# Folding the modulation scale into the key and value weights of a decode step on eight cores

## The chip, the cores and the metric

The kernel is one launch on the 8 cores of one Trainium2 chip. Each core does a share of the prompt's rows and one of the eight sample sequences; the cores don't talk to each other. The time is that of the slowest core on the device, in microseconds (us), median of three runs.

## The reference, cut to what matters

One transformer layer with adaptive modulation, for 1024 prompt tokens and for 8 sample sequences of 8 tokens:

```python
sh_a, sc_a, g_a, sh_f, sc_f, g_f = split(silu(c) @ w_ada + b_ada, 6)     # vectors of 1024 features
z = rms(x) * (1 + sc_a) + sh_a            # rms(x) = x * rsqrt(mean(x*x) + 1e-6), one factor for each token
qa, ka, va, qr, kr, vr, gr = split(z @ w_in)
mix = concat(dilated_attention(qa, ka, va), retention(qr, kr, vr, gr))
x = x + g_a * (mix @ w_out)
x = x + g_f * (relu((rms(x) * (1 + sc_f) + sh_f) @ w_ff1) ** 2 @ w_ff2)
y = rms(x) * (1 + sc_l) + sh_l            # sh_l, sc_l from silu(c) @ w_ada_f + b_ada_f
```

Every core makes keys and values of 704 tokens for the attention and of all 1024 for the retention, and everything after that for its own 128 tokens and 8 sample rows.

## The kernel before, in words

The program is written out by hand for each engine, with semaphores between them; nothing is scheduled by a compiler. The engines are TensorE (PE), VectorE (DVE), ScalarE (ACT), GpSimd (POOL) and SyncE (SP), which only issues DMAs.

**Start.** SP issues eight loads of `x` (1032 tokens by 128 features each, block `k`), then the first two blocks of modulation weights and of key weights. ACT squares the eight blocks of `x`, DVE adds the squares, PE sums them over the partitions (L1229), ACT and DVE make the inverse norm of every token, and DVE and POOL multiply the eight blocks by it (L835, L508). Meanwhile PE makes the first halves of the scale `SC_A` and of the shift `SH_A`. A block of 512 modulation values is called a *mod*: `mod_products(m)` (L1243) multiplies a loaded block of 2 MB by the silu of `c` on PE, ACT copies the row (L592), `mod_turn(m)` (L1253) turns it into a column and DVE's `finish_mod` (L843, L850) adds the bias. Then `modulate` applies scale and shift to `x`.

**Splitting.** Products are made in two roundings: `z_high` and `z_low` (L612, L893) split the modulated `x`, `split_high` and `split_low` (L602, L877) split a block of weights `w_parts`, and three products (high by high, high by low, low by high) are summed.

**Key and value stage.** A *sub* is 256 columns of weights: `ka0`, `ka1`, `kr`, `va0`, `va1`, `vr0`, `vr1`. A *unit* is one sub for 128 tokens, 24 matmuls (L1277), or the 8 sample rows for one sub (`sample_products`, L1266). The six units of `ka0` and `ka1` are made together, feature block after feature block (L1297), as the blocks of `z` become ready; then come 39 units in the order of `UNITS`. PE writes into six banks in turn, ACT copies each unit out (L661).

**Mods in between.** Sixteen mods are needed. Two are loaded late. Of the other fourteen, nine are made by PE at places of the unit order (`MOD_AFTER`), and five (`ROW_MODS`) by DVE as eight sums of 1024 products each (`row_sums`, L868), spread over its own unit order by `ROW_AT`. Loads of mods alternate between two slots of SBUF: `load_mod(m)` waits until mod `m-2` has been used, on SP, where each wait holds back every load behind it.

DVE works through a list of its own: for each unit index `u` in turn the weight splits, the rotations of keys (`rope_keys`, `rotate_keys`), the sums of the sample rows (`sum_sample`) and the row sums. The order of the work on every engine is thus fixed by these lists.

After the last unit PE makes queries and gates for the own rows (`own`, L1336), then retention, attention, `w_out` (L1580 holds the first feed-forward matrix, L1621 the second) and the end.

Of the kernel before, what the change touches and what calls it, by code (L numbers as in the profile page):

```python
# [24 lines left out]
P = 128  # L25
# [38 lines left out]
MODS = [(SC_A, 0), (SH_A, 0), (SC_A, 1), (SH_A, 1)] + [(m, h) for m in (G_A, SC_F, SH_F, G_F, SC_L, SH_L) for h in (0, 1)]  # L64
HALF = D // 2
HK = K // 2

# [5 lines left out]
KV_BANKS = 6  # L73
# [10 lines left out]
UNITS = [(s, t) for s, name in enumerate(SUBS) if s == 0 or s >= WIDE for t in (range(AT) if "a" in name else (RT, *range(RT)))]  # L84
FIRST_UNIT = {s: [v for v, _ in UNITS].index(s) for s in range(len(SUBS)) if s == 0 or s >= WIDE}
DONE_AFTER = {s: sum(v <= s for v, _ in UNITS) for s in range(len(SUBS))}

SPLITS = [(0, 0, 2), (1, 0, 2), (0, 2, K), (1, 2, K), (2, 0, 4), (2, 4, 6), (2, 6, K)] + [(s, 0, K) for s in range(3, len(SUBS))]


def splits_until(s, k=K - 1):

    return next(n + 1 for n, (v, lo, hi) in enumerate(SPLITS) if v == s and lo <= k < hi)


GROUPS = 4
SAMPLE_UNITS = [u for u, (s, t) in enumerate(UNITS) if t == RT]
EARLY_MODS, LATE_MODS = 4, 2
# [7 lines left out]
ROW_AT = {first + n: (r, range(at * n, at * n + at)) for r, (first, at) in zip(range(1, len(ROW_MODS)), ((6, 8), (16, 2), (22, 2), (28, 2)))  # L106
          for n in range(ROW_SUMS // at)}
# [142 lines left out]
def program(nc, io):  # L250
    with ExitStack() as ctx:
# [8 lines left out]
        with ExitStack() as c:  # L260
# [8 lines left out]
        b_ada = held("b_ada", [P, 8 * K])  # L269
# [44 lines left out]
        raw_sub = lambda s: half2[s % 2].rearrange("p (k c) -> p k c", c=SUB)  # L314
# [45 lines left out]
        chunk = lambda s, cols: slot[s].rearrange("p (k c) -> p k c", c=cols)  # L360

# [4 lines left out]
        x_in = [sem(f"x_in{k}") for k in range(K)]  # L366
# [7 lines left out]
        (exp_c, c_ready, cleared, squared, summed, ss_made, v_ready, root_done, inv_ready, inv_pool, norm_v, norm_p, affine,  # L374
# [6 lines left out]
             "exp_c", "c_ready", "cleared", "squared", "summed", "ss_made", "v_ready", "root_done", "inv_ready", "inv_pool", "norm_v",  # L381
             "norm_p", "affine", "z_hi_done", "z_lo_done", "mod_mm", "mrow_ready", "mod_turned", "mod_done", "w_hi_done",
# [44 lines left out]
        def _(sp):  # L427
            for k in range(K):
                sp.dma_start(x[:, k, :], io["xT"][:, k, :]).then_inc(x_in[k], 16)

# [3 lines left out]
            def load_mod(m):  # L434

                if m >= 2:
                    sp.wait_ge(*mod_used(m - 2))
                sp.dma_start(slot[m % 2], io["w_mod"][m]).then_inc(mod_in[m % 2], 16)

            def load_sub(s):  # L440

                if s >= 2:
                    sp.wait_ge(w_lo_done, splits_until(s - 2))
                    if UNITS[FIRST_UNIT.get(s - 2, 0)][1] == RT:
                        sp.wait_ge(kv_done, FIRST_UNIT[s - 2] + 1)
# [44 lines left out]
        def _(pool):  # L490
# [35 lines left out]
            pool.wait_ge(w_lo_done, len(SPLITS))  # L526
# [6 lines left out]
            pool.wait_ge(z_own_done, 1)  # L533
# [8 lines left out]
            pool.wait_ge(kv_evac, len(UNITS))  # L542
# [15 lines left out]
        def _(act):  # L558
            steps = Steps(act, act_steps)
            act.dma_start(c_raw, io["c"]).then_inc(c_in, 16)  # L560
            act.dma_start(pack, io["pack"]).then_inc(pack_in, 16)
            act.dma_start(ident[:], io["ident"]).then_inc(pack_in, 16)
            act.dma_start(b_ada[:], io["b_ada"]).then_inc(pack_in, 16)
# [4 lines left out]
            for k in range(K):  # L568
                act.wait_ge(x_in[k], 16)
                if k >= 3:  # L570
                    act.wait_ge(summed, k - 2)
                act.activation(sq_x[k % 2] if k else sq_sum, x[:, k, :], ACT.Square).then_inc(squared, 1)


            act.wait_ge(cleared, 2)
            act.activation(stat[:, 36:37], ones[:, 0:1], ACT.Ln)
            for j, cols in enumerate(THIRDS):
                act.wait_ge(v_ready, j + 1)
                steps.done(act.activation(inv_r[:, cols], inv_v[:, cols], ACT.Ln))
            steps.wait()  # L580
            for j, cols in enumerate(THIRDS):
                act.activation(inv_r[:, cols], inv_r[:, cols], ACT.Exp, scale=-0.5).then_inc(root_done, 1)

            def mod_row(m):
# [3 lines left out]
                if m:  # L588
                    act.wait_ge(mod_turned, n)
                else:  # L590
                    act.wait_ge(c_ready, 1)
                act.copy(mrow, ps[:, 6, :]).then_inc(mrow_ready, 1)  # L592

            def split_high(n):
# [5 lines left out]
                elif s > 2:  # L600
                    act.wait_ge(kv_done, DONE_AFTER[s - 2])
# [1113 lines left out]
```

## Time and profile before

| | |
|---|---|
| Median of three runs | 448.49 us (447.0 to 448.5) |
| Span of the profiled execution, slowest core | 443.7 us (the cores: 439.2 to 443.7) |
| PE busy | 411.6 us, 93% |
| DVE busy | 209.7 us, 47% |
| ACT busy | 119.0 us, 27% |
| DMA | 99.54 MB, mean 224 GB/s |

The span runs from the first to the last instruction of the slowest core. The profiled execution has no time of its own beside its span; the median of the runs is 4.8 us above that span, which is taken as what lies around the program. PE's share of 93% holds some 90 dummy matmuls of the start, which only keep it busy (L1223, 180 records, two for each). A matmul of 32-bit floats leaves two records in the trace, one in the rounded format leaves one.

### The profile page before, as it was taken

The page shows a single profiled execution, that of the slowest core. Times are in us where ns is not written, and L with a number is a line of the kernel's source. Part 1 is how long each engine was busy: PE and PEld are TensorE (multiplying, and loading weights), DVE is VectorE, ACT ScalarE, POOL GpSimd, SP SyncE. Part 2 cuts the span into 40 slices and gives each one's busy share as a digit, 9 for nine tenths or more (in the row PEclk, how much of TensorE's full clock was granted, in tenths as well). Part 3 has the DMA queues.
Part 4 walks back from the last instruction along what each step waited for, and adds up shares of the span by engine and source line. Part 5 has one row for each costly group of instructions (what it writes and reads, how often), then busy time and mean ns, then how long its engine had stood idle before and what let it go on. Part 6 is the DMA issues. An engine that isn't in the chain of part 4 may idle for free.

```text
span 443.7 us, 7775 instructions; the slowest of 8 cores (439.2 to 443.7 us)
## 1 busy us (share of the span) xinstructions
PE 411.6 (93%) x3358; PEld 368.3 (83%) x3358; DVE 209.7 (47%) x452; ACT 119.0 (27%) x234; POOL 29.2 (7%) x38
## 2 busy tenths in 40 slices
PE   8467599999999999999999999997999999999992
PEld 8436357789989898798999776795899999999991
DVE  0559956889999857300046469324221111010104
ACT  2560626261212321211212257631221111000001
POOL 1009210100000000300400010000000000000000
PEclk9979799999999999999999999998999999999997
DMA  7999569334544695995899101799669787878001
GB/s 198 315 343 346 171 238 289 138 117 168 178 186 155 244 288 207 318 343 219 262 291 352 62 7 68 248 322 337 234 216 331 266 322 243 329 229 319 25 0 50
DMA packets 10065, 99.54 MB, mean 224 GB/s; under 512 B 1520, under 2 KB 1664, under 8 KB 4144
## 3 DMA queue, kind: packets, MB, share of 16 engines
q1 hardware_dynamic: 7776, 88.67, 57.3%
q0 software_dynamic: 1680, 9.91, 7.5%
q8 instruction: 26, 0.43, 0.4%
q10 hardware_dynamic: 576, 0.48, 0.4%
q14 instruction: 7, 0.06, 0.1%
HBM read 97.67 MB, written 1.38 MB: 223 GB/s over the span
## 4 chain that ended last, share of the span: by engine, by line
PE 75%; DMA 12%; DVE 7%; issue 2%; ACT 1%; SPq 1%; DVEq 0%; ACTq 0%
PE ps L1277 18%; PE ps L1580 13%; PE ps L1621 13%; PE ps L1297 7%; DMA ring<-in_w_mod 4%; DMA xr<-in_w_mod 4%; PE ps L1336 4%; DMA xr<-in_xT 4%; PE ps L1243 4%; PE ps L1402 2%; PE ps L1392 2%; DVE tmp L868 1%; PE ps L1477 1%; PE ps L1488 1%; DVE xr L835 1%
## 5 line engine op out<-in xcount | busy, mean ns | idle before, releaser
L1277 PE MATMUL ps<-w_parts,z_hi 128*128 128x256 f32 (+3 forms) x588 | 107.7, 284 | 0.0
L1277 PEld LDWEIGHTS ps<-w_parts,z_hi 128*128 128x128 f32 (+1 forms) x588 | 89.7, 185 | 5.6 <-issue 3.8
L1277 PE MATMUL ps<-w_parts,z_lo 128*128 128x256 f32 (+3 forms) x294 | 83.2, 283 | 0.0
L1277 PEld LDWEIGHTS ps<-w_parts,z_lo 128*128 128x128 f32 (+1 forms) x294 | 54.5, 186 | 0.3
L1580 PE MATMUL ps<-mid,ring 128*128 128x136 f32 x384 | 46.2, 279 | 0.0
L1580 PEld LDWEIGHTS ps<-mid,ring 128*128 128x128 f32 x384 | 45.2, 190 | 0.8 <-issue 0.8
L1621 PE MATMUL ps<-mid,ring 128*128 128x136 f32 x384 | 45.5, 279 | 0.0
L1621 PEld LDWEIGHTS ps<-mid,ring 128*128 128x128 f32 x384 | 44.9, 190 | 0.0
L868 DVE CUSTOM_DVE_ANT_1 tmp<-ring,vr_room 128x1024 f32<-128x1024 f32 x24 | 29.4, 1224 | 4.7 <-DMA ring<-in_w_mod 4.0
L1197 DVE SCALAR_TENSOR_TENSOR mid<-ps,mod,mid 128x128 f32<-128x128 f32 (+1 forms) x16 | 3.9, 284 | 52.7 <-PE ps L1621 52.7
L1187 DVE TENSOR_TENSOR mid<-mid 128x136 f32<-128x136 f32 x32 | 9.2, 299 | 39.3 <-ACT mid L791 39.3
L1297 PE MATMUL ps<-w_parts,z_hi 128*128 128x512 f32 x84 | 22.6, 418 | 5.4 <-ACT w_parts L602 5.4
L1297 PEld LDWEIGHTS ps<-w_parts,z_hi 128*128 128x128 f32 x84 | 16.0, 194 | 9.9 <-issue 5.7
L661 ACT COPY xr<-ps 128x256 f32<-128x256 f32 (+3 forms) x26 | 11.0, 423 | 47.9 <-PE ps L1277 47.5
L1223 PE MATMUL ps<-ones 128*128 128x128 f32 x180 | 22.4, 288 | 1.2 <-POOL ones L493 1.2
L1223 PEld LDWEIGHTS ps<-ones 128*128 128x128 f32 x180 | 22.2, 205 | 1.6 <-POOL ones L493 1.2
L791 ACT ACTIVATE mid<-ps 128x136 f32<-128x136 f32 x32 | 8.9, 284 | 51.2 <-PE ps L1580 49.4
L843 DVE TENSOR_REDUCE red<-ps 128x8 f32<-128x32 f32 x11 | 2.1, 189 | 40.1 <-PE ps L1253 40.0
L868 DVE CUSTOM_DVE_ANT_1 vr_room<-ring,vr_room 128x1024 f32<-128x1024 f32 x16 | 19.6, 1222 | 0.4
L877 DVE TENSOR_TENSOR w_parts<-ring,w_parts 128x512 fp32r<-128x512 f32 (+3 forms) x11 | 16.6, 1511 | 5.4 <-ACT w_parts L602 5.4
L1336 PE MATMUL ps<-late,ring 128*128 128x136 f32 x160 | 19.1, 280 | 0.0
L1336 PEld LDWEIGHTS ps<-late,ring 128*128 128x128 f32 x160 | 18.8, 190 | 0.1
(230 smaller groups left out, 564.9 us busy)
## 6 DMA issues: line engine op xcount, KB each, us to landing
ring<-in_w_mod SPq DMA_DIRECT2D x14, 2048.0 KB, 12.7
ring<-in_w_ff SPq DMA_DIRECT2D x12, 2048.0 KB, 9.2
ring<-in_w_kv SPq DMA_DIRECT2D x8, 1024.0 KB, 14.8
late<-in_w_ff SPq DMA_DIRECT2D x4, 2048.0 KB, 10.1
xr<-in_xT SPq DMA_DIRECT2D x8, 516.0 KB, 13.5
ring<-in_w_out SPq DMA_DIRECT2D x2, 2048.0 KB, 14.1
mid<-in_cache_k POOLq DMA_DIRECT2D x1, 2560.0 KB, 13.3
late<-in_cache_v POOLq DMA_DIRECT2D x1, 2560.0 KB, 24.3
```

What stands on the lines that cost most here:

```text
L661: act.copy(dst, cols[0:rows]).then_inc(kv_evac, 1)
L791: act.activation(relu[j % 4], ps[:, j % KV_BANKS, 0:ROWS], ACT.Relu).then_inc(h_relu, 1)
L868: steps.then(dve.tensor_tensor_reduce(room, as_row(slot[m % 2][:, b * D:(b + 1) * D]), c_rows[i], 1.0, 0.0, ALU.mult, ALU.add, row_red[:, ...
L877: dve.tensor_tensor(low, raw_sub(s)[:, lo:hi, :], high.bitcast(F32), ALU.subtract).then_inc(w_lo_done, 1)
L1187: dve.tensor_tensor(hid[:, j, :], relu[j % 4], relu[j % 4], ALU.mult).then_inc(h_done, 1)
L1223: pe.matmul(ps[:, 5, 0:P], ones[:], ones[:], start=True, stop=True)
L1243: mm = pe.matmul(ps[32 * g:32 * g + 32, bank, :], cpad[:, k, :], w[:, k, :], start=(k < 4), stop=(k >= 4))
L1277: mm = pe.matmul(out, z[:, k, cols], w, start=(k == 0 and n == 0), stop=(k == K - 1 and n == 2))
L1297: mm = pe.matmul(ps[0:cols.stop - cols.start, u, 0:WIDE * SUB], z[:, k, cols], w_parts[:, :, part, k, :], start=(k == 0 and n == 0), stop= ...
L1336: mm = pe.matmul(ps[:, bank, n * ROWS:(n + 1) * ROWS], w[:, k, (first + n) * P:(first + n + 1) * P], z_own[:, k, :], start=(k == 0), stop= ...
L1580: return pe.matmul(ps[:, j % KV_BANKS, 0:ROWS], w[:, k, (j % 4) * P:(j % 4 + 1) * P], z2[:, k, :], start=(k == 0), stop=(k == K - 1))
L1621: mm = pe.matmul(ps[:, o % KV_BANKS, 0:ROWS], w[:, j, :], hid[:, j, :], start=(j == 0), stop=(j == FF // P - 1))
```

## The change

The scale is no longer applied to `x`, but to the weights: `z @ w = n * (x @ (s*w)) + (shift @ w)`, with `n` the norm of the token and `s = 1 + sc_a`. So

- `x` is split as it is loaded, without norm and without scale (`take_x`, `z_low`). The scale's weights come in eight blocks of 128 features (`w_scale`), each with the block of `x` and the block of `ka` that belong to it (24 loads), and PE makes 128 values of the scale for each block (`scale_products`, `scale_turn`), between the products of the block before.
- `split_high` on ACT multiplies by the scale, and `split_low` on DVE became a multiply and subtract. For the later subs each of them is 8 instructions of 256 columns in place of one of 2048.
- The norm is applied where ACT copies a unit out of PSUM (`take_unit`). `token_norms` makes it inside the `ka` stage.
- The shift goes through the sample units, of which there are now seven (one for each sub) in place of three: a third row of `cpad` holds the shift, `spread_shift` on PE spreads its product over the partitions into bank 5, and `add_shift` on DVE adds it to all tiles of a sub. Units go through five banks in place of six. `sum_sample` runs seven times in place of three.
- `z_own` is normed and modulated for itself (DVE, and eight instructions on ACT).
- There are 14 mods in blocks of 512: 4 by DVE in place of 5, and 8 by PE in the unit order, where there were 5.

```diff
-MODS = [(SC_A, 0), (SH_A, 0), (SC_A, 1), (SH_A, 1)] + [(m, h) for m in (G_A, SC_F, SH_F, G_F, SC_L, SH_L) for h in (0, 1)]
+MODS = [(m, h) for m in (SH_A, G_A, SC_F, SH_F, G_F, SC_L, SH_L) for h in (0, 1)]
...
+KEY_UNITS = [(0, t) for t in range(AT)]
+KR_UNITS = [(2, 0), (2, 1), (2, 2), (0, RT), (2, 3), (1, RT), (2, 4), (2, 5), (2, RT), (2, 6), (2, 7)]
+UNITS = KEY_UNITS + KR_UNITS + [(s, t) for s in range(3, len(SUBS)) for t in ((RT, *range(AT)) if s < 5 else (RT, *range(RT)))]
...
-ROW_MODS = (4, 5, 6, 9, 10)
+ROW_MODS = (2, 4, 6, 8)
...
-MOD_AFTER = {18: 7, 27: 8, 33: 11, 37: 12, 41: 13}
+MOD_AFTER = {13: 3, 20: 5, 27: 7, 33: 9, 42: 10, 45: 11}
...
+ROW_AT = {first + n: (r, range(2 * n, 2 * n + 2)) for r, first in zip(range(len(ROW_MODS)), (9, 16, 28, 35)) for n in range(ROW_SUMS // 2)}
+SPREAD_AFTER = {SAMPLE_UNITS[s] + (1 if s < 3 else 4): s for s in range(len(SUBS))}
...
             for k in range(K):
+                sp.dma_start(scale_w(k), io["w_scale"][k]).then_inc(sc_in[k], 16)
                 sp.dma_start(x[:, k, :], io["xT"][:, k, :]).then_inc(x_in[k], 16)
+                sp.dma_start(ka_raw[:, k, :], io["w_ka"][k]).then_inc(ka_in[k], 16)
...
+            for kind, n in (("m", 0), ("m", 1), ("m", 2), ("m", 3), ("s", 3), ("s", 4), ("m", 4), ("m", 5), ("s", 5),
+                            ("m", 6), ("m", 7), ("s", 6), ("m", 8), ("m", 9), ("s", 7), ("m", 10), ("m", 11)):
...
+            def take_x(k):
                 act.wait_ge(x_in[k], 16)
...
+                act.copy(z_hi[:, k, :], x[:, k, :]).then_inc(z_hi_done, 1)
+                if k > 1:
+                    act.wait_ge(summed, k - 1)
+                act.activation(sq_x if k else sq_sum, x[:, k, :], ACT.Square).then_inc(squared, 1)
...
+                if t == RT:
+                    if s:
+                        act.wait_ge(s_summed, s)
+                    for g in range(GROUPS):
+                        act.copy(s_parts(name)[:, g, :], ps[32 * g:32 * g + DS, unit_bank(u), 0:SUB])
...
+                for s in range(3, len(SUBS) - 1):
+                    if u == FIRST_UNIT[s]:
+                        for k in range(K):
+                            split_high(s + 1, k)
...
+                for v in (3, 4):
+                    if u == FIRST_UNIT[v + 1]:
+                        dve.wait_ge(kv_evac, u)
+                        add_shift(v, slice(0, AT))
+                        dve.wait_ge(kv_added, v + 1)
+                        sum_sample(v)
+                for v in range(3, len(SUBS) - 1):
+                    if u == FIRST_UNIT[v]:
+                        for k in range(K):
+                            split_low(v + 1, k)
...
                 if u in ROW_AT:
                     row_sums(*ROW_AT[u])
...
+            def scale_products(k):
+
+                cols = slice((k % 4) * P, (k % 4 + 1) * P)
+                pe.wait_ge(sc_in[k], 16)
```

In the new order unit 6 is the first of `kr`, 17 of `va0`, 24 of `va1`, 31 of `vr0`, 40 of `vr1`, and 48 the last; 9, 11, 14, 17, 24, 31 and 40 are the sample units. Lines of the changed kernel are given with its own numbers.

SP's queue of loads, the later part (`in_w_mod` is a mod, `in_w_kv` a sub; `mod_mm` counts mods used by PE, `mod_sum_done` those used by DVE). Before: mods 9 and 8, sub 6, mods 10 and 11, the last sub, mod 12.

```order
L438 DMA ring<-in_w_mod 128x4096 [waits mod_mm]
L438 DMA ring<-in_w_mod 128x4096 [waits mod_sum_done]
L446 DMA ring<-in_w_kv 128x2048 [waits w_lo_done]
L438 DMA ring<-in_w_mod 128x4096 [waits mod_mm]
L438 DMA ring<-in_w_mod 128x4096 [waits mod_sum_done]
L446 DMA ring<-in_w_kv 128x2048 [waits kv_done,w_lo_done]
L438 DMA ring<-in_w_mod 128x4096 [waits mod_sum_done]
```

Now: mods 6 and 7, sub 6, mods 8 and 9, and the last sub.

```order
L466 DMA ring<-in_w_mod 128x4096 [waits mod_sum_done]
L466 DMA ring<-in_w_mod 128x4096 [waits mod_mm]
L475 DMA ring<-in_w_kv 128x2048 [waits kv_done,w_lo_done]
L466 DMA ring<-in_w_mod 128x4096 [waits mod_sum_done]
L466 DMA ring<-in_w_mod 128x4096 [waits mod_mm]
```

Each odd mod, which is for PE, now stands directly behind an even one, whose slot DVE frees.

DVE, around the first unit of `vr0`, before: the split of `vr1`, the sample sum, then the first two of the eight row sums of mod 10, and a mod of PE is finished.

```order
L877 TENSOR_TENSOR w_parts<-ring,w_parts 128x2048 [waits w_hi_done]
L970 TENSOR_REDUCE vr_s<-vr_room 8x256 [waits kv_evac]
L868 ISA tmp,row_red<-ring,vr_room 128x1024 [waits kr_ready,mod_sum_done,c_row_in,mod_in0]
L868 ISA row_red 128x1
L868 ISA tmp,row_red<-ring,vr_room 128x1024 [waits dve_steps]
L868 ISA row_red 128x1
L843 TENSOR_REDUCE red<-ps 128x8 [waits mod_turned,mod_done,dve_steps]
```

Now, at the same place (unit 31): the shift of `va1`, the sample sum of `va1`, the eight splits of `vr1`, and only then the last two row sums of mod 6, which free the slot for mod 8.

```order
L987 TENSOR_TENSOR xr<-xr,ps 128x6x256 [waits shift_made,kv_evac,dve_steps]
L978 TENSOR_REDUCE xr<-vr_room 8x256 [waits kv_evac,kv_added]
L910 SCALAR_TENSOR_TENSOR w_parts<-ring,mod,w_parts 128x256 [waits w_hi_done] x8
L897 ISA tmp,row_red<-ring,vr_room 128x1024 [waits c_row_in,mod_in0]
L897 ISA row_red 128x1
L897 ISA tmp,row_red<-ring,vr_room 128x1024 [waits dve_steps]
L897 ISA row_red 128x1
L879 SCALAR_TENSOR_TENSOR mod<-row_red,b_ada 128x8 [waits dve_steps]
```

What moved: two row sums and the signal that frees a slot of the mods now stand behind the shift, the sample sum and the splits of unit 31.

## Rows read from the trace of the kernel before

**Rows 1.** The page's line of what the DMA engines moved, GB/s in 40 slices.

```profile
GB/s 198 315 343 346 171 238 289 138 117 168 178 186 155 244 288 207 318 343 219 262 291 352 62 7 68 248 322 337 234 216 331 266 322 243 329 229 319 25 0 50
```

**Rows 2.** The chain that ended last, pieces of it: start, us, engine and line.

```profile
6.28 16.45 DMA xr<-in_xT
...
91.47 1.07 PE ps L1266 x16
...
126.83 1.85 PE ps L1243 x16
...
132.16 19.83 PE ps L1277 x168
...
154.77 9.79 DMA ring<-in_w_mod
...
210.23 7.41 PE ps L1336 x64
...
324.60 0.87 PE ps L1253 x8
```

**Rows 3.** By stretch: us, PE, PEld, DVE, ACT, POOL busy, clock, DMA share, GB/s.

```profile
49.90:55.20 5.30, 5.26 (x13) 3.96 (x14) 5.26 (x7) 5.27 (x5) 0.00 (x0) 0.50 0.13 56
...
91.40:152.00 60.60, 60.53 (x520) 58.28 (x524) 58.14 (x132) 15.62 (x29) 0.00 (x0) 1.00 0.52 190
```

**Rows 4.** PE in order of time: start, us, line, matmuls, idle before.

```profile
49.94 2.90 PE L1297 MATMUL ps<-w_parts,z_hi 128*128 128x512 f32 x6 [5.36 <-ACT w_parts L602]
...
71.62 1.56 PE L1297 MATMUL ps<-w_parts,z_lo 128*128 128x512 f32 x6
...
75.82 1.56 PE L1297 MATMUL ps<-w_parts,z_lo 128*128 128x512 f32 x6
```

**Rows 5.** Single mod loads issued at 128.74, 154.77, 155.24: us to landing.

```profile
ring<-in_w_mod SPq DMA_DIRECT2D x1, 2048.0 KB, 8.3
...
ring<-in_w_mod SPq DMA_DIRECT2D x1, 2048.0 KB, 9.8
...
ring<-in_w_mod SPq DMA_DIRECT2D x1, 2048.0 KB, 15.9
```

**Rows 6.** DVE by shape: count, busy us, mean ns of one, idle before.

```profile
L877 DVE TENSOR_TENSOR w_parts<-ring,w_parts 128x2048 fp32r<-128x2048 f32 x4 | 9.1, 2286 | 2.8 <-ACT w_parts L602 2.8
L970 DVE TENSOR_REDUCE vr_s<-vr_room 8x256 f32<-8x1024 f32 x2 | 3.9, 1970 | 5.0 <-ACT vr_room L656 5.0
L877 DVE TENSOR_TENSOR w_parts<-ring,w_parts 128x1536 fp32r<-128x1536 f32 x2 | 3.5, 1750 | 0.0
L962 DVE TENSOR_TENSOR xr<-xr,pack 128x256 f32<-128x256 f32 x8 | 3.4, 425 | 0.3
...
L1039 DVE TENSOR_TENSOR mid<-ps,late 128x256 f32<-128x256 f32 x16 | 6.5, 408 | 4.4 <-PE ps L1392 3.7
```

**Rows 7.** DVE in order of time: two ropes, two rotations, two row sums.

```profile
94.02 1.16 DVE L938 TENSOR_TENSOR tmp<-xr,pack 128x192 f32<-128x192 f32 x4
...
95.97 1.16 DVE L938 TENSOR_TENSOR tmp<-xr,pack 128x192 f32<-128x192 f32 x4
...
114.03 0.89 DVE L938 TENSOR_TENSOR tmp<-xr,pack 128x128 f32<-128x128 f32 x4
...
115.82 0.89 DVE L938 TENSOR_TENSOR tmp<-xr,pack 128x128 f32<-128x128 f32 x4
...
131.87 1.22 DVE L868 CUSTOM_DVE_ANT_1 tmp<-ring,vr_room 128x1024 f32<-128x1024 f32 x1
...
133.14 1.22 DVE L868 CUSTOM_DVE_ANT_1 tmp<-ring,vr_room 128x1024 f32<-128x1024 f32 x1
```

**Rows 8.** ACT by shape: count, busy us, mean ns of one, idle before.

```profile
L612 ACT CAST z_hi<-xr 128x1032 fp32r<-128x1032 f32 x8 | 8.4, 1054 | 13.1 <-DVE xr L888 13.0
...
L661 ACT COPY xr<-ps 128x256 f32<-128x256 f32 x18 | 6.7, 374 | 38.0 <-PE ps L1277 38.0
...
L656 ACT COPY vr_room<-ps 8x256 f32<-8x256 f32 x12 | 4.4, 365 | 1.6 <-PE ps L1266 1.3
```

More of the change, by code:

```diff
@@ L72 @@
 WIDE = 2
-KV_BANKS = 6
+UNIT_BANKS, KV_BANKS = 5, 6
 def attention_columns(a):
@@ L569, in _ @@
+            act.activation(stat[:, 36:37], ones[:, 0:1], ACT.Sqrt)
+            def take_x(k):
                 act.wait_ge(x_in[k], 16)
[L570 to L579, printed above, removed]
@@ L604, in z_high @@
-            def z_high(k):
-                act.wait_ge(norm_p if k in POOL_NORM else norm_v, POOL_NORM.index(k) + 1 if k in POOL_NORM else k + 1)
-                act.wait_ge(mod_done, 2 if k < HK else 4)
-                if k not in DVE_AFFINE:
-                    steps.then(act.activation(x[:, k, DS:], x[:, k, DS:], ACT.Identity, scale=mod[:, SC_A, k, 0:1],
-                                              bias=mod[:, SH_A, k, 0:1]))
-                act.wait_ge(affine, k + 1)
-                act.copy(z_hi[:, k, :], x[:, k, :]).then_inc(z_hi_done, 1)
@@ new lines, in sum_sample, with add_shift @@
+                dve.wait_ge(kv_evac, SAMPLE_UNITS[s] + 1)
+                dve.tensor_reduce(total, s_parts(name).rearrange("p g n -> p n g"), mybir.AxisListType.X, ALU.add).then_inc(s_summed, 1)
+            def add_shift(s, ts, last=True):
+                name = SUBS[s]
+                n = ts.stop - ts.start
+                half = SUB * int(name[2:] or 0)
+                part = {"ka": k_tok, "kr": kr, "va": v_tok, "vr": vr}[name[:2]][:, ts, half:half + SUB]
+                dve.wait_ge(shift_made, s + 1)
+                ins = dve.tensor_tensor(part, part, ps[:, 5, 0:SUB].unsqueeze(1).broadcast_to([P, n, SUB]), ALU.add)
+                ins.then_inc(kv_added, 1) if last else steps.done(ins)
@@ L998, in _ @@
-                    steps.wait()
+                    steps.done(dve.tensor_copy(z_own[:, :, OWN:], cpad[:, :, SAMPLE_COLS]))
+                    dve.tensor_tensor(z_own[:, :, 0:OWN], z_own[:, :, 0:OWN],
+                                      inv_row[:, 0:OWN].unsqueeze(1).broadcast_to([P, K, OWN]), ALU.mult).then_inc(z_own_raw, 1)
+                if u == FIRST_UNIT[6] + 6:
+                    dve.wait_ge(kv_evac, u - 1)
+                    add_shift(6, slice(0, 4), last=False)
+            dve.wait_ge(kv_evac, len(UNITS))
@@ L1001, in _ @@
+            add_shift(6, slice(4, RT))
+            steps.wait()
             dve.wait_ge(own_tabs_in, 32)
@@ new lines, in scale_turn, with token_norms @@
+            def scale_turn(k):
+                cols = slice((k % 4) * P, (k % 4 + 1) * P)
+                pe.wait_ge(sc_row, k + 1)
+                if k:
+                    pe.wait_ge(sc_ready, k)
+                pe.matmul(ps[:, 7, 2 * k:2 * k + 2], mrow[:, cols], pick_c, start=True, stop=True).then_inc(sc_turned, 1)
+            def token_norms():
+                pe.wait_ge(summed, K - 1)
+                for i in range(RT + 1):
+                    cols = retention_columns(i) if i < RT else slice(0, P)
+                    pe.matmul(ps[:, 6, i:i + 1], sq_sum[:, cols], ones[:, 0:1], start=True, stop=True)
+                for at, cols in ((0, slice(OWN_AT, OWN_AT + OWN)), (OWN, slice(0, DS))):
+                    at += RT + 1
+                    mm = pe.matmul(ps[:, 6, at:at + cols.stop - cols.start], ones[:], sq_sum[:, cols], start=True, stop=True)
+                mm.then_inc(ss_made, 1)
@@ L1278, in products @@
                 return mm
[L1281 to L1287 removed]
+            pe.wait_ge(c_ready, 1)
+            scale_products(0)
+            warm(2)
+            pe.wait_ge(ada_in, 16)
+            scale_turn(0)
+            warm(8)
             for k in range(K):
```

531 lines of the change are left out of this document (289 added, 242 removed).

## The prediction

> **What bounds the kernel now.** Read the chain that ended last first, then the stretches, then PE in order of time. The reader is to see three parts. Up to 49.9 us PE makes no key products: the chain runs through the loads of `x` until 22.7 us [rows 2] and then through squares, norm, scale and shift on DVE and ACT. From 49.94 [rows 4] the `ka` units are made, done when the first sample unit starts at 91.47 [rows 2]; then 39 units and five mods until `own` starts at 210.23 [rows 2], 118.8 us in which PE is busy without a pause worth the name. What follows, 443.7 - 210.2 = 233.5 us, the change leaves alone. Second, DVE: between 91.4 and 152.0 it is busy 58.1 of 60.6 us [rows 3], as full as PE, and the chain has a piece at 154.77 that is the load of a mod [rows 2]: slots of mods freed by DVE are already as tight as PE's own work. A cut of the start moves PE forward; it moves DVE's list only as far as DVE's list has room.
>
> The profiled span is 443.7 us, the median of the runs 448.5. I make the sum in the span and add the 4.8 us between them.
>
> **The start, what it gives.** The first block needs `w_scale`, `x` and `w_ka`, 1.31 MB, beside 0.47 MB of small loads. At 198 GB/s in the first slice of 11.1 us [rows 1] that has landed at 9 to 10 us. Then, one after the other, `z_high` 1.05 and the square as long [rows 8], the copy of the scale row, the turn, the scale and the split, some 2 us: first product at 14 us, where it was 49.9. The first matmuls run slow: between 49.9 and 55.2 the granted clock was 0.50, the 1.2 GHz level, after 5.4 us of idle PE [rows 3, 4]. Half speed for 5.3 us costs 2.65 us; I charge that again. A block of 18 products takes 75.82 - 71.62 = 4.20 us [rows 4]. The scale products are 128 wide; 512 wide took 1.85 and 256 wide 1.07 [rows 2], so 0.67 by the same line (not under 0.3, not over 1.07). With 0.2 for the turn a block takes 5.1 us. Seven are 35.5, the eighth 4.2. `token_norms` is 11 small matmuls; a 136-wide one took 7.41/32 = 0.23 us [rows 2], so at most 2.5, I take 2.4. Sum: 14 + 2.65 + 35.5 + 2.4 + 4.2 = 59 us (55 to 63). The stage before ended at 91.5: **32.5 us ahead.** ACT and DVE have three 1.05 to 1.25 us passes a block between them and one split each, under 4 us, hidden below PE's 5.1. The data: by 33.3 us the engines had moved 9.5 MB, by 44.4 13.3 MB [rows 1]; the 24 loads and the small ones are 11.0 MB, so the last block lands at 37 to 40 us and PE reaches it at 52. It is hidden with 12 us to spare.
>
> The Trainium skill (DMA: Bandwidth & Descriptors, Bandwidth) speaks against this part: loads should be batched to 1 MiB or more, with 138 GB/s stated for 64 KB and 341 for 1 MB. The new loads are 256 to 516 KB. An estimate halfway between, 240 GB/s, would bring the last block at 46 us, still ahead of PE; the eight 516 KB loads of this trace moved in slices of 198 to 343 GB/s, so no run here shows the penalty when many are in flight. The sum goes by the rows.
>
> **What PE gets more.** A unit takes 19.83/7 = 2.83 us, a sample unit 1.07, a mod 1.85 and its turn 0.43 [rows 2]. New after the `ka` stage: four sample units 4.3, three mods 6.8, seven `spread_shift` of 256 columns at 0.23 x 256/136 = 0.44, 3.1 us. Together 14.2. **If nothing else waited** PE would reach `own` at 59 + 118.8 + 14.2 = 192.0, 18 us early.
>
> **What DVE gets.** Its list from unit 9 on, priced: a row sum 133.14 - 131.87 = 1.27; a rotation 1.8, a rope 1.95 [rows 7]; `sum_sample` 1.97 [rows 6]; eight splits of 256 columns: one alone takes 0.42 [rows 6], the next can start some 0.08 before its end as in the rotations, so 2.75 (2286 ns as one instruction [rows 6]; 3.4 if they don't overlap); `add_shift` of six tiles 1.75, of eight 2.3 by the sizes 1536 and 2048 [rows 6]. Its one operand lies in PSUM, and no row has that at this size; at 256 columns PSUM cost 408 against 425 ns [rows 6], so I take them as equal. Then the waits for ACT: a sample unit's four copies (4 x 0.37 [rows 8]) and the shift's 0.37 stand between `sum_sample` of one sub and the splits behind it, 2.0 us each time, from sub 4 on.
>
> DVE can start at 71: PE's unit 8 ends at 59 + 1.85 + 3 x 2.83 + 0.86 + 1.85 = 72, and the mod for the first row sums, issued at 61, has landed by 69.5 to 71 [rows 5]. Up to the end of the second row mod (unit 19): 16 sums 20.3, three shifts 5.8, three sample sums 5.9, two ropes 3.9, two subs of splits 5.5, two rotations 3.6, one finished mod 0.35, one wait 2.0, 0.4 for the spread: 47.8, so 118.8. From there to the end of the third (unit 31): eight sums 10.2, seven rotations 12.6, two shifts 3.5, two sample sums 3.95, two subs of splits 5.5, two mods 0.7, a copy 0.2, two waits 4.0: 40.7, so **159.5**.
>
> **Where PE then stands.** SP issues mods 6 and 7 when row mod 4 is used, at 118.8. The first of such a pair landed after 9.8, the second after 15.9 us [rows 5]: mod 7 at 135.1. PE ends unit 27 at 59 + 1.85 + 17 x 2.83 + 5 x 1.07 + 3 x 1.85 + 4 x 0.43 + 4 x 0.44, and some 2.5 us of waits for the spread of `ka1` and the copy of mod 3: 126. It waits 9.0 us in front of `mod_products(7)`. Behind that in PE's queue are all later units.
>
> Mods 8 and 9 go out at 159.5 and mod 9 lands at 175.8. PE ends unit 33 at 135.1 + 1.85 + 2.65 (slow clock again, as after the idle of [rows 4]) + 5 x 2.83 + 1.07 + 0.87 = 155.7 and waits **20.1 us** in front of `mod_products(9)`. This wait is in the order of the lists, not in DVE's backlog: the last two sums of mod 6 stand behind the splits of `vr1`, those behind the sample unit 31, and PE comes to mod 9 two units after unit 31. Even with an idle DVE it is 1.9 + 2.75 + 2.5 + 16.3 - 5.7 = 17.8 us.
>
> After 175.8: 1.85 + 2.65, unit 34 and thirteen more 14 x 2.83 = 39.6, unit 40 1.07, three turns 1.3, two spreads 0.9, mods 10 and 11 3.7: 226.9. DVE's last row mod ends at 192, so mod 10 lands at 202, needed at 205; hidden, with 3 us to spare. Before, the same kind of sum is 2.0 us short of the 118.8 measured, so I add as much: `own` at 229, **18 us later** than 210.2. Nothing behind `own` is later by itself: the last `add_shift` is done before the key transposes, two `own` blocks of 3.7 us on.
>
> Span 443.7 + 18 = 462, time **466 us**.
>
> **Rivals.**
> 1. *The lead survives (faster).* One mechanism: a slot freed on DVE never holds PE, so the 18 us stay; 443.7 - 18 + 4.8 = 430. It decides from the point where the waits for mods 7 and 9 together are under 18 us. For it: PE is the bound in most stretches, and the priced sums could be high. Against: the 17.8 us that the order alone makes.
> 2. *Only the forced wait (no change).* DVE faster than priced, mod 7 in time, the clock held: -32.5 + 14.2 + 17.8 = -0.5, 448.
> 3. *The blocks come slowly (slower still).* The start is bound by the 24 loads, at half the rate of [rows 1]: last block at some 72, `ka` done at 80, all later work 21 us later: 487. Against: loads of this size are in those rows.
> 4. *DVE is longer than priced.* Splits without overlap, 1 us more for each shift, twice the wait for ACT: 4 x 0.65 + 5 + 3 x 2 = 14 us, 480.
>
> **Chances.** The forecast 0.69 (458 to 474); rival 4, in full or half, 0.14; rival 3 0.04; rival 2 0.06; rival 1 0.07. The range 452 to 480 leaves out rivals 1 and 3 and most of 2. Its lower end: `ka` done at 55, the pair's second mod 2 us sooner, no slow clock, 3 us less on DVE, together 14. A measurement of this kernel tells 0.5% (2.2 us) from no change. Faster 0.08, same 0.05, slower 0.87.
>
> **What the profile after would show.** First product near 14 us, first mod of the unit stage near 59. PE idle 7 to 11 us in front of the mod between units 27 and 28 and 18 to 24 us in front of that between 33 and 34, both put down to a load of a mod, the granted clock at 0.50 behind each. DVE near full from 71 to 160. The stretch behind `own` as long as before. I am wrong if the second wait is short: then the slot was free sooner than the order of the lists says; or if the first product comes after 20 us.

## Result: 5.9% slower, and the profile after

Median after: 475.19 us (472.77 to 478.63, four runs); before, in the same runs, 448.5 us. The ratio is 1.0593, 95% interval 1.0554 to 1.0633. The forecast was 466 us, in a range of 452 to 480. In some executions, of the kernel before too, cores got a lower granted clock and the time was up to 14% longer; the ratios leave the clearly longer ones out.

The profiled execution took 478.63 us, 1.8 us above the span of its slowest core, 476.8. The other cores' spans reach from 459.5 to 470.8. The page's line of GB/s in 40 slices, now of 11.9 us, as in [rows 1]:

```profile
GB/s 216 314 311 320 230 270 168 264 295 44 129 308 6 2 194 246 1 194 340 291 196 299 358 58 4 66 267 303 327 165 282 327 285 331 253 289 276 77 1 47
```

The start is full. Slices 13, 14 and 17 (6, 2 and 1 GB/s), in the unit stage, are new: the DMA engines have nothing to do there, although mods are wanted. The chain that ended last, with the pieces that answer to [rows 2]:

```profile
5.93 15.65 DMA xr<-in_xT
...
59.16 2.31 PE ps L1304 x16
...
89.04 10.73 DMA ring<-in_w_mod
...
124.57 17.36 DMA ring<-in_w_mod
141.98 3.64 PE ps L1304 x16
...
170.30 16.18 DMA ring<-in_w_mod
186.52 3.64 PE ps L1304 x16
...
241.29 7.41 PE ps L1440 x64
```

L1304 makes a mod's products (L1243 before), L1440 is `own`. The first mod of the unit stage starts at 59.16, some 32 us sooner than the stage began before. Then the chain goes through DVE's sums and two loads of mods, and `own` starts at 241.29, where it was 210.23.

On this slowest core, core 1, and on core 0 the granted clock was 0.81 from about 60 to 215 us, and lower yet around the idle times of PE; a mod at 0.81 took 2.31 us in place of 1.92; the stretch from 70 to 130 shows it. The stretches of core 1 (the first line) and core 2 (us, busy PE, PEld, DVE, ACT, POOL, clock, DMA share, GB/s):

```profile
70.00:130.00 60.00, 57.64 (x450) 48.95 (x449) 51.81 (x115) 20.84 (x51) 0.00 (x0) 0.81 0.63 179
```

```profile
70.00:130.00 60.00, 55.74 (x492) 48.51 (x490) 53.91 (x121) 20.69 (x51) 0.00 (x0) 1.00 0.60 194
130.00:190.00 60.00, 28.09 (x210) 21.49 (x211) 31.18 (x65) 15.10 (x37) 0.00 (x0) 0.74 0.44 144
190.00:233.00 43.00, 43.00 (x365) 38.98 (x364) 18.30 (x27) 11.78 (x27) 3.74 (x7) 1.00 0.69 233
```

So I read core 2 for the size of the waits. Between 130 and 190 PE was busy for 28 of 60 us and DVE for 31 of 60: neither is full, each waits for the other by way of a load. PE's waits from 60 to 233 (in total, times, longest), and the two mods on PE on the same core:

```profile
PE ps L1304 <- DMA ring<-in_w_mod: 32.1, 2, 22.3
PE ps L1364 <- ACT xr L643: 2.5, 1, 2.5
PE ps L1314 <- ACT mrow L628: 1.5, 1, 1.5
```

```profile
139.63 3.64 PE L1304 MATMUL ps<-ring,cpad 128*32 128x512 f32 x16 [9.85 <-DMA ring<-in_w_mod]
182.49 3.26 PE L1304 MATMUL ps<-ring,cpad 128*32 128x512 f32 x16 [22.29 <-DMA ring<-in_w_mod]
```

The first is mod 7, behind unit 27, the second mod 9, behind unit 33. Both took 3.3 to 3.6 us instead of the 1.9 of other mods: the clock is low behind the idle time, 0.74 as the mean of the stretch. SP's own list on core 2 shows when they were asked for, and DVE's row why mods 8 and 9 could not go sooner:

```profile
121.91 0.80 SPq L466 DMA_DIRECT2D ring<-in_w_mod  x2
122.81 0.39 SPq L475 DMA_DIRECT2D ring<-in_w_kv  x1
166.13 0.80 SPq L466 DMA_DIRECT2D ring<-in_w_mod  x2
```

```profile
153.90 1.75 DVE L987 TENSOR_TENSOR xr<-xr,ps 128x1536 f32<-128x1536 f32 x1 [1.18 <-issue]
155.69 2.00 DVE L978 TENSOR_REDUCE xr<-vr_room 8x256 f32<-8x1024 f32 x1
160.22 3.27 DVE L910 SCALAR_TENSOR_TENSOR w_parts<-ring,mod,w_parts 128x256 fp32r<-128x256 f32 x8 [2.52 <-ACT w_parts L621]
163.41 1.22 DVE L897 CUSTOM_DVE_ANT_1 tmp<-ring,vr_room 128x1024 f32<-128x1024 f32 x1
...
164.67 1.23 DVE L897 CUSTOM_DVE_ANT_1 tmp<-ring,vr_room 128x1024 f32<-128x1024 f32 x1
...
165.94 0.17 DVE L879 SCALAR_TENSOR_TENSOR mod<-row_red,b_ada 128x8 f32<-128x8 f32 x1
```

Shift, sample sum, a wait for ACT and the splits stand between unit 30 and the last two sums of mod 6 (L897); 0.2 us after the start of L879, which finishes the mod, SP asks for mods 8 and 9, and PE has been idle since 160.2.

### The profile page after: what moved, and what is told of

It reads as the page before. It is cut to its first block, busy times and chain, and to the rows that moved or that the text cites. A ratio compares the mean times of both kernels' runs of the same rounds, so it can differ in the third digit from the quotient of the medians.

```text
span 476.8 us, 8143 instructions; the slowest of 8 cores (459.5 to 476.8 us)
## 1 busy us (share of the span) xinstructions
PE 432.8 (91%) x3468; PEld 378.0 (79%) x3468; DVE 209.6 (44%) x476; ACT 135.6 (28%) x300; POOL 14.8 (3%) x31
## 4 chain that ended last, share of the span: by engine, by line
PE 69%; DMA 17%; DVE 8%; issue 2%; ACT 2%; SPq 1%; DVEq 0%; ACTq 0%
PE ps L1373 16%; PE ps L1685 12%; PE ps L1726 12%; DMA ring<-in_w_mod 9%; PE ps L1394 5%; PE ps L1304 4%; DMA xr<-in_w_mod 4%; PE ps L1440 4%; DMA xr<-in_xT 3%; DVE vr_room L897 3%; PE ps L1507 2%; PE ps L1497 1%; PE ps L1582 1%; DVE w_parts L910 1%; PE ps L1593 1%
## 5 line engine op out<-in xcount | busy, mean ns | idle before, releaser
L1373 PE MATMUL ps<-w_parts,z_hi 128*128 128x256 f32 (+3 forms) x588 | 122.0, 309 | 0.0
L1373 PEld LDWEIGHTS ps<-w_parts,z_hi 128*128 128x128 f32 (+1 forms) x588 | 101.9, 212 | 12.1 <-issue 10.1
L1373 PE MATMUL ps<-w_parts,z_lo 128*128 128x256 f32 (+3 forms) x294 | 89.0, 303 | 0.0
L1373 PEld LDWEIGHTS ps<-w_parts,z_lo 128*128 128x128 f32 (+1 forms) x294 | 62.3, 212 | 0.3
L1304 PE MATMUL ps<-ring,cpad 128*32 128x512 f32 x128 | 20.4, 766 | 26.9 <-DMA ring<-in_w_mod 26.6
L1304 PEld LDWEIGHTS ps<-ring,cpad 128*32 128x32 f32 x128 | 3.9, 126 | 35.4 <-DMA ring<-in_w_mod 27.0
L910 DVE SCALAR_TENSOR_TENSOR w_parts<-ring,mod,w_parts 128x256 fp32r<-128x256 f32 (+1 forms) x40 | 19.1, 534 | 15.1 <-ACT w_parts L621 7.6
L653 ACT ACTIVATE xr<-ps,stat 128x256 f32<-128x256 f32 (+3 forms) x26 | 12.9, 520 | 38.8 <-PE ps L1373 38.1
L897 DVE CUSTOM_DVE_ANT_1 vr_room<-ring,vr_room 128x1024 f32<-128x1024 f32 x16 | 19.6, 1222 | 1.0 <-issue 0.6
L897 DVE CUSTOM_DVE_ANT_1 tmp<-ring,vr_room 128x1024 f32<-128x1024 f32 x16 | 19.6, 1225 | 0.5
L827 ACT ACTIVATE mid<-mid 128x136 f32<-128x136 f32 x8 | 2.5, 317 | 58.7 <-DVE mid L1262 58.7
L1440 PE MATMUL ps<-late,ring 128*128 128x136 f32 x160 | 19.1, 280 | 0.0
L1440 PEld LDWEIGHTS ps<-late,ring 128*128 128x128 f32 x160 | 18.8, 190 | 0.1
```

Of the source, the lines that this page charges most:

```text
L653: act.activation(dst, ps[0:rows, unit_bank(u), 0:width], ACT.Identity, scale=inv_col[0:rows, i:i + 1]).then_inc(kv_evac, 1)
L897: steps.then(dve.tensor_tensor_reduce(room, as_row(slot[m % 2][:, b * D:(b + 1) * D]), c_rows[i], 1.0, 0.0, ALU.mult, ALU.add, row_red[:, ...
L910: dve.scalar_tensor_tensor(out=low, in0=raw, scalar=mod[:, SC_A, k, 0:1], in1=high.bitcast(F32), op0=ALU.mult, op1=ALU.subtract).then_inc( ...
L1304: mm = pe.matmul(ps[32 * g:32 * g + 32, bank, :], cpad[:, k, :], w[:, k, :], start=(k < 4), stop=(k >= 4))
L1373: mm = pe.matmul(out, z[:, k, cols], w, start=(k == 0 and n == 0), stop=(k == K - 1 and n == 2))
L1440: mm = pe.matmul(ps[:, bank, n * ROWS:(n + 1) * ROWS], w[:, k, (first + n) * P:(first + n + 1) * P], z_own[:, k, :], start=(k == 0), stop= ...
```

## The experiments

Each kernel ran beside the kernel before on the same chip. Lines of `MOD_AFTER` read {unit: mod}. First four kernels that take the two waits apart.

**Mods 9, 10 and 11 later on PE.**

```diff
-MOD_AFTER = {13: 3, 20: 5, 27: 7, 33: 9, 42: 10, 45: 11}
+MOD_AFTER = {13: 3, 20: 5, 27: 7, 41: 9, 45: 10, 47: 11}
```

> Only the places of three mods in PE's unit order move: mod 9 from behind unit 33 to behind unit 41, mod 10 from 42 to 45, mod 11 from 45 to 47. Nothing is left out. Theory (the 22 us wait in front of mod 9 comes from the order of the lists, PE reaches it before its slot can have been refilled): mod 9 has landed at about 181 when PE is at unit 41, the wait is under 1 us, the first wait (mod 7, 5 to 10 us) stays; sum 4 on DVE is done some 8 us sooner, as it no longer stands behind the finishing of mod 9, so mod 10 is there in time too. 'own' starts at 208 to 212 instead of 229 to 241, time 450 to 458. Rival (DVE has more work than fits): the units themselves then wait for splits and row sums, PE's waits move to the next units and the time stays above 468.

452.2 us, ratio 1.0081 (1.0056 to 1.0107). The large wait is gone (at most 2.7 us are left of it), and that for mod 7 stayed, 10.0 of these 12.7 us on core 2:

```profile
PE ps L1304 <- DMA ring<-in_w_mod: 12.7, 2, 10.0
```

`own` starts at 207.8 to 214.4 on the eight cores. One table with three numbers takes back 23 of the 27 us.

**The sums of mod 6 one unit earlier on DVE.**

```diff
-ROW_AT = ... zip(range(len(ROW_MODS)), (9, 16, 28, 35)) ...
+ROW_AT = ... zip(range(len(ROW_MODS)), (9, 16, 27, 35)) ...
```

> Only the eight row sums of mod 6 are moved, from the unit indexes 28 to 31 on DVE to 27 to 30, so that the last two no longer stand behind the shift, the sample sum, the wait for ACT and the splits of unit 31. Nothing is left out. Theory (forced wait by the order of the lists): mods 8 and 9 are issued 10 to 13 us sooner (at 151 to 157 instead of 162 to 170), mod 9 lands as much sooner, the wait in front of it falls from 22 to about 10, the time to 462 to 467. Rival (DVE's total work sets it): the same work stands ahead of the issue wherever the last two sums are, mods 8 and 9 go out less than 4 us sooner, and the time is above 471.

462.38 us, ratio 1.0311 (1.0284 to 1.0337). No work was taken away, and on core 2 the pair went out at 152.08 instead of 166.13, on the other cores 8 to 16 us sooner:

```profile
118.89 0.81 SPq L466 DMA_DIRECT2D ring<-in_w_mod  x2
119.80 0.38 SPq L475 DMA_DIRECT2D ring<-in_w_kv  x1
152.08 0.80 SPq L466 DMA_DIRECT2D ring<-in_w_mod  x2
```

The longest wait there fell from 22.3 to 12.1 us. The rival, by which DVE's amount of work sets the time wherever the two sums stand, is refuted for this wait.

**Row sums on a quarter of their columns.** This leaves out three quarters of mods 2, 4, 6 and 8.

```diff
-dve.tensor_tensor_reduce(room, as_row(slot...), c_rows[i], ...)
+dve.tensor_tensor_reduce(room[:, 0:1], as_row(slot...)[:, 0:1], c_rows[i][:, 0:1], ...)
```

> Each of the 32 row sums takes only the first quarter of its columns, so mods 2, 4, 6 and 8 come out wrong; order, waits and loads are those of the changed kernel. A row sum falls from 1.27 to about 0.4 us, 28 us less on DVE. Theory (the first wait is DVE's backlog, the second the order of the lists): mods 6 and 7 go out before 110, the wait for mod 7 is gone (under 1 us), but that for mod 9 stays at 15 to 20 us, as the last sums of mod 6 still stand behind the work of unit 31, and that behind PE's unit 30. Time 452 to 462. Rival (both waits are backlog): the second falls under 8 us too, time under 446. It also prices the backlog: what is gained against the changed kernel is what DVE's length costs.

463.44 us, ratio 1.0356 (1.0316 to 1.0396). A sum took 0.42 instead of 1.22 us. The wait for mod 9 stayed, at 16.9 to 20.1 us on all cores; core 2 had no other for a load:

```profile
PE ps L1304 <- DMA ring<-in_w_mod: 16.9, 1, 16.9
```

The first wait shrank to under 1 us on four cores, on the other four it was 2.9 to 4.6. Mods 6 and 7 went out at 114 to 117, not before 110: with short sums DVE waits for PE's units there, which I had not counted, and the time is 1.4 us above the expected band. That 26 us less work on DVE buys only 11 to 12 us, and leaves this wait nearly whole, is a strong sign that the second wait is one of order.

**The shift on one column.** Every `add_shift` works on 1 of 256 columns, so the shift is missing in nearly all keys and values.

```diff
-dve.tensor_tensor(part, part, ps[:, 5, 0:SUB]...broadcast_to([P, n, SUB]), ALU.add)
+dve.tensor_tensor(part[:, :, 0:1], part[:, :, 0:1], ps[:, 5, 0:1]...broadcast_to([P, n, 1]), ALU.add)
```

> The changed kernel with add_shift on one column in place of 256 in each tile (so the shift is missing in the keys and values but for one column; the output is not the reference's). Spreads, sample units and all waits stay. It prices the shift on DVE: 1.75 or 2.3 us less each time. Theory (sums on DVE go straight into the waits for mods 7 and 9, on cores where PE is there first): three of them lie ahead of the second row mod, mods 6 and 7 go out 4 to 6 us sooner (116 to 120), two more ahead of the third, 8 and 9 go out 6 to 9 us sooner (154 to 163), the time is 465 to 469. Rival (DVE waits for PE and ACT anyway around the sample units, so a shorter add_shift is only more idle time): less than 2 us sooner, time above 471.

467.42 us, ratio 1.042 (1.0391 to 1.045). Mods 6 and 7 went out at 114.7 to 119.2, 8 and 9 at 154.2 to 161.2: microseconds on DVE go into these waits, here 8 us for the whole shift.

**Then: who holds the loads back on SP?** The odd mods go into the slot that PE frees, but are issued behind the even ones, which wait for DVE.

```diff
-("m", 6), ("m", 7), ("s", 6), ("m", 8), ("m", 9)
+("m", 7), ("m", 6), ("s", 6), ("m", 9), ("m", 8)
```

> Only SP's queue is changed: mod 7 is issued ahead of mod 6, and mod 9 ahead of mod 8. Places of the mods on PE and row sums stay. Nothing is left out. Theory (mods 7 and 9, which go into the slot that PE frees, come late only because they stand behind a load that waits for DVE, in SP's queue): mod 7 goes out at 105 to 112 and mod 9 before 140, both waits on PE are gone (under 1 us each). DVE's row mods are no faster: the fourth is done at 178 to 184, mod 10 lands at 188 to 195, and PE, which is at unit 42 by 176, waits there 12 to 18 us. 'own' at 212 to 218, time 447 to 454. Rival (the loads themselves are slow, the odd one of a pair takes 16 us because of the traffic, or PE is not ahead by so much): waits of over 4 us stay in front of mods 7 or 9.

Some 460 us, ratio 1.0275 (1.025 to 1.0299), 6 us above the expected band. Both waits for mods 7 and 9 are gone on every core, and that for mod 10 is there, 7.4 to 14.1 us. The kernel before had its loads this way round: in each pair of this part of the queue the load that waits for PE stood ahead of the one that waits for DVE, and the change turned both pairs about. What I had missed is a third wait. PE's waits on core 4, and ACT's list there:

```profile
PE ps L1304 <- DMA ring<-in_w_mod: 14.1, 1, 14.1
PE ps L1314 <- ACT mrow L628: 9.0, 3, 5.3
PE ps L1364 <- ACT xr L643: 2.0, 1, 2.0
```

```profile
133.07 1.50 ACT L638 COPY vr_room<-ps 8x256 f32<-8x256 f32 x4 [12.61 <-DVE xr L978]
134.58 0.47 ACT L643 ACTIVATE xr<-ps,b_ada 128x256 f32<-128x256 f32 x1
134.95 3.29 ACT L621 ACTIVATE w_parts<-ring,mod 128x256 fp32r<-128x256 f32 x8
138.14 1.18 ACT L653 ACTIVATE xr<-ps,stat 128x256 f32<-128x256 f32 x3
139.21 0.58 ACT L628 COPY mrow<-ps 128x512 f32<-128x512 f32 x1
```

ACT waited 12.6 us for DVE's sample sum (L978), then made the splits, and only then copied mod 7's row for which PE waited 5.3 us. With the waits for loads gone, DVE's list reaches PE by way of ACT.

**The same with mod 10 behind unit 46, mod 11 behind 47.** The kernel ran twice; the first time no ratio came of it (460.2 to 468.5 us, with the lower clock that the last section tells of).

> As the run with only SP's queue changed, and mods 10 and 11 on PE behind units 46 and 47 in place of 42 and 45. Nothing is left out; DVE still makes four mods. Theory: the wait in front of mod 10 falls to 0 to 5 us, 'own' at 200 to 206, time 438 to 445. Rival (DVE's list is too long wherever the mods stand, and PE then waits behind ACT and DVE for spreads, splits and sample sums, or for the query weights, which are loaded into the slot of mod 10): time above 448.

> The same kernel as the run with the odd mods first and mod 10 late, whose executions were disturbed. In its trace the waits for mods 7 and 9 were gone, but PE waited 5.3 us for the copy of mod 7's row on ACT and 3.5 us for mod 10; on its quiet cores 'own' started at 204 to 212. Theory: time 445 to 450 (0.994 to 1.005 of the kernel before): SP's order and one place on PE give back nearly all of the 26 us that the change cost, with DVE's four mods as they are. Rival: above 452, then the rest lies in DVE's list.

Second run: 449.56 us, ratio 1.0039 (1.0013 to 1.0065): back to the kernel before, not faster, with `own` at 203.9 to 210.8. Its trace still has 8.6 us of waits for ACT's copies on core 6.

**Places only, mod 7 too.**

```diff
+MOD_AFTER = {13: 3, 20: 5, 30: 7, 43: 9, 46: 10, 47: 11}
```

> The four mods stay on DVE as in the changed kernel; only the places on PE are moved: mod 7 from 27 to 30, 9 from 33 to 43, 10 from 42 to 46, 11 from 45 to 47. Nothing is left out. Theory (forced waits by the order of the lists, and behind them the chain of DVE's row mods): the waits for mods 7 and 9 are gone (under 2 us together), but mod 10 can only be loaded when the fourth row mod is done, at 178 to 185, and lands at 190 to 196, where PE waits some 3 to 8 us; 'own' at 203 to 207, time 443 to 449, below the 452 of the run with mods 9, 10 and 11 moved. Rival (the first wait was no cost of its own, its time would be waited elsewhere): 450 to 455.

453.03 us, ratio 1.0102 (1.006 to 1.0143): no better than the first experiment, so here the rival was right. The waits for mods fell to 3.5 to 7.3 us a core, but those behind ACT rose from 3.5 to 5.8 a core in the first experiment to 6.2 to 8.5. In all kernels with four mods on DVE and later places, the fourth of them is ready, and mod 10 asked for, only at 180 to 188; `own` comes 23 to 28 us after that.

**So take mods off DVE.** Two of four:

```diff
-ROW_MODS = (2, 4, 6, 8)
-MOD_AFTER = {13: 3, 20: 5, 27: 7, 33: 9, 42: 10, 45: 11}
+ROW_MODS = (2, 4)
+MOD_AFTER = {13: 3, 20: 5, 30: 6, 32: 7, 36: 8, 38: 9, 42: 10, 45: 11}
```

> Mods 6 and 8 are made by PE in place of DVE (four sums of DVE's kind instead of four mods become two), the mods on PE stand behind the units 13, 20, 30, 32, 36, 38, 42 and 45. Nothing is left out. It costs PE two mods and two turns, 4.6 us, and takes 16 row sums, 20 us, off DVE. Theory (both waits come from slots that DVE frees; the lead of 32 us at the start is real): no wait for a mod over 2 us from unit 27 on, 'own' starts at 197 to 203, ahead of the 210 of the kernel before, time 434 to 442, faster than before. Rival 1 (the lead is lost to the clock or to work that PE got more of, not to the waits): time 446 or more. Rival 2 (the start's lead is given back behind 'own', where loads or tables are not ready): 'own' near 200, but the stretch behind it longer than the 233 to 235 us of both kernels.

446.83 us, ratio 0.9962 (0.9939 to 0.9985). No wait for a mod is left, but 7 to 10 us of others are, and the time is 5 us above the expected band. Core 2:

```profile
PE ps L1364 <- ACT xr L643: 4.5, 2, 2.5
PE ps L1314 <- ACT mrow L628: 2.6, 2, 1.5
```

`own` started at 205.2 to 208.2, not 197 to 203: rival 1's time, by a cause that I had not named. Were it DVE again, through ACT?

**One mod on DVE, the last.**

```diff
+ROW_MODS = (8,)          # its sums at the unit indexes 32 to 35
+MOD_AFTER = {12: 2, 15: 3, 19: 4, 22: 5, 26: 6, 29: 7, 36: 9, 42: 10, 45: 11}
```

> DVE makes one mod (8, late, where it has room) in place of four; PE makes 2, 4 and 6 too, and the mods on PE stand behind units 12, 15, 19, 22, 26, 29, 36, 42 and 45. Nothing is left out. In the run with two mods on DVE no wait for a mod was left, but PE still waited 7 to 10 us in other places (spreads of the shift and turns behind ACT, which waits for DVE's sample sums), and 'own' started at 207 on core 1. Theory (that rest is DVE's backlog between 70 and 135 us, handed on through ACT): 8 sums of mod 2 and 8 of mod 4 less in that stretch, 20 us, PE's waits from 60 to 200 us fall under 4 us, for one more mod on PE, 2.3 us; 'own' at 199 to 203, time 436 to 442, faster than before by 1.5% or more. Rival (the waits behind ACT have to do with ACT's own length or with the order of its list, not with DVE): the waits stay at 7 to 10, 'own' at 208 or later, time 446 to 450.

**440.39 us, ratio 0.9831 (0.9807 to 0.9855): faster than both kernels, by 1.7% against the one before.** The waits behind ACT are gone with DVE's sums. (With `ROW_MODS_EARLY` at 0 the edit also drops ACT's wait for the first two row mods at the first unit of `vr0`; in the changed kernel those were done 25 us or more before that unit.) From the first mod to `own`, core 2:

```profile
60.79:202.03 141.24, 141.12 (x1211) 118.26 (x1211) 75.69 (x169) 53.03 (x125) 3.74 (x7) 1.00 0.69 232
```

PE is busy for 141.12 of 141.24 us at the full clock, and this length is 141.2 us on all eight cores. DVE has half of the time free.

**Two mods on DVE, both late (6 and 8).**

```diff
+ROW_MODS = (6, 8)        # sums from the unit indexes 26 and 33 on
+MOD_AFTER = {12: 2, 15: 3, 19: 4, 22: 5, 29: 7, 36: 9, 42: 10, 45: 11}
```

> As the run with one mod on DVE, but DVE makes mod 6 too (unit indexes 26 to 29, then mod 8 from 33 on), PE one less. Nothing is left out. Theory (DVE has room from 125 us on, PE has none): PE saves one mod and its turn, 2.3 us, without a wait of over 1 us in its place: 'own' at 196.5 to 201, time 437 to 439.5, 0.3 to 0.6% below the 440.4 of the run with one mod. Rival (DVE's sums hold back the release of the slot for mod 8 and so for mod 10, or the splits of unit 31): a wait of more than 2 us in front of mod 10 or a split, time 441 or more.

442 to 444 us, ratio 0.9902 (0.9874 to 0.993), the rival's side: mod 9 again stood behind mod 8 on SP, and PE waited 1.7 to 5.7 us for it, not for mod 10 or a split as the rival had it. With mod 9 issued first, and mod 10 behind unit 43:

> The run with mods 6 and 8 on DVE waited 2.3 to 5.7 us in front of mod 9, which stands behind mod 8 in SP's queue, and mod 8 waits for DVE. Here SP issues mod 9 ahead of mod 8, and mod 10 stands behind unit 43 in place of 42. Nothing is left out. Theory (that place in SP's queue was the only new wait): no wait for a mod over 0.5 us up to mod 10, under 2 us in front of it; one mod and turn less on PE than in the run with one mod on DVE: 'own' 138 to 141 us after the first mod of the stage (141.2 there), time 0.97 to 0.983 of the kernel before. Rival (DVE's eight more sums push its list back until PE waits behind ACT, or the fourth slot comes late): 'own' 142 us or more after that mod, ratio 0.984 or more.

439.19 us, ratio 0.9814 (0.9779 to 0.9849), `own` 140.1 to 141.9 us after the first mod, where 138.9 were due (1.2 us are a wait for a row copy on ACT): not told apart from the kernel with one mod, as the intervals overlap.

## Why the prediction was right, and which steps missed

| step | forecast | measured |
|---|---|---|
| first product, us from the start | 14 | 13.5 (core 1), 12.1 to 16.0 |
| first mod of the unit stage | 59 | 59.2, 58.1 to 61.4 |
| mods 6 and 7 asked for | 118.8 | 119.8 to 124.2 |
| wait for mod 7 | 9.0 | 5.0 (core 1), 9.85 (core 2), 2.5 to 9.9 |
| mods 8 and 9 asked for | 159.5 | 162.3 to 169.9 |
| wait for mod 9 | 20.1 | 19.4 to 22.6 |
| `own` | 229 | 228.3 to 241.3 |
| from `own` to the end | 233.5 | 235.5 (core 1), 231.2 to 235.9 |

**The start** came out right in sum, not in its parts. I charged 2.65 us for slow first matmuls; there were none on seven cores, where the first six took 1.63 or 1.64 us (2.13 on core 6). Instead the first two blocks took 6.3 us each, not 5.1, with short waits for ACT's split and its scale row (0.2 to 0.4 us each). Two errors of some 2.5 us cancelled, which is luck. The engines moved 311 to 320 GB/s in slices 2 to 4, a little under the 315 to 346 of [rows 1], and no block of PE waited for a load. The Trainium skill (DMA: Bandwidth & Descriptors, Bandwidth) advises batching loads to 1 MiB or more, and the estimate made from its figures was 240 GB/s; the trace does not bear that out as a cost here, with 24 loads of 256 to 516 KB queued together.

**What PE got more**, 14.2 us, was right. The kernel with one mod on DVE shows PE's work alone, 141.2 us with three mods and turns more (6.9 us), so 134.3 for the changed kernel; my sum was 133.0, or 135 with the 2.0 that I added (by the rows it is 2.2). On core 2, 134.3 and 36.1 of waits make 170.4 of the 173.5 us measured; the rest is the slow clock behind the waits, where the two mods alone took 3.1 us more. The forecast charged 2.65 us for each wait.

**DVE's list** was 1 to 5 us short at the second mod and 3 to 10 at the third. The eight splits took 3.25 to 3.28 us, not 2.75, the waits for ACT 2.5 to 2.6, not 2.0, and on core 1 there was the lower clock of PE on top. The shift with an operand in PSUM cost 1.75 and 2.29 us, as priced.

**The forced wait** is the step that carries the result. The forecast was 17.8 us even with an idle DVE; with quarter sums it was 16.9 to 20.1, and an exchange of two pairs of loads on SP takes it away. But I called it a matter of order and not of backlog as if nothing lay behind it. Behind it lies the backlog: with the places moved, the time stops at 449 to 453 us and not at the 430 of rival 1, because the sample sums are late, which reach PE through ACT (9.5 to 10.9 us of waits a core in the second run with mod 10 late), and the fourth mod, which holds back the load of mod 10. The first path, ACT's wait for a sample sum with the row copy queued behind it, was in no term of my sum.

**What is missing between 466 and 475.** I put 4.8 us between span and time. In the profiled executions here it is 1.8 (478.63 and 476.8, 439.78 and 438.0, 450.62 and 448.8); the other 3 us stood for another execution's slowest core. In the changed kernel the cores are further apart than before, 459.5 to 476.8 against 439.2 to 443.7, and the slowest counts. The median of the eight spans is 469 us here and 466 to 467 in the three other executions, 4 to 7 us above my span of 462: `own` starts at 233.6 in the median, not at 229, and seven of them need 1.2 to 2.4 us more behind it. The slowest core adds the remainder: 471.0 to 474.5 in the other executions, and 476.8 here, with core 1's lower clock, so the middle of the four times does not hang on that clock. That 466 came within 2% owes something to errors of opposite sign, as in the start.

## What to carry to other kernels

A new order of the work moves each engine by another amount. Here PE moved 32 us forward, the slots that DVE frees did not keep up, and what ties the two, a slot freed by one and a queue of loads in which the other's load stands second, decides. Ask of each load who frees its slot and who is queued in front of it; a load that waits for the slow engine must not stand ahead of one that doesn't. And when a wait is taken out, look at once for the next path by which the same late engine reaches the critical one.

## Hardware behaviour that was not expected

- **Neighbouring cores.** The second mod of the pair asked for at 163 to 170 us took, on cores 0 to 7, 13.97, 16.18, 15.94, 13.90, 14.79, 16.21, 16.10 and 13.91 us. Two of them in the chains of cores 2 and 3:

```profile
166.50 15.94 DMA ring<-in_w_mod
```

```profile
163.43 13.90 DMA ring<-in_w_mod
```

In each pair of neighbours (0 and 1, 2 and 3, and so on) the core that asked later waited longer, by 1.4 to 2.2 us. It is not only the later hour: core 0 asked at 166.3 and core 5 at 165.4, and core 0's load was the faster. The traces of the kernels with the sums one unit earlier, with quarter sums and with the shift on one column show the same for this load in all twelve pairs, by 1.0 to 2.8 us. That neighbours share something is an inference; no run took them apart.
- **Clock.** The 0.81 on cores 0 and 1 lies between the two levels. Among the four executions of the changed kernel it is in this one alone (0.905 and 0.908 as their mean, against 0.946 to 0.961 on all cores of the three others), but it is not of this kernel: in the trace with the odd mods first and mod 10 late, cores 0 and 1 had 0.81 from 130 to 260 us. Mean clocks under 0.93 were seen in executions of seven other kernels, the one before included, and every time on both cores of a neighbouring pair. The kernel with one mod on DVE had 1.00 throughout the stage, with PE busier. What starts it stays open.
